# Projecting the first attention head's values inside the mLSTM stage, into a buffer that outlives it

**Profile.** One profiled execution on the slowest core, in us unless ns is written; L12 is line 12 of the kernel. 1 busy time (PEld: TensorE's weight loads), 2 busy tenths in 40 slices (PEclk: granted clock), 3 DMA queues, 4 the chain that ended last, 5 costly groups with the idle time before them and its releaser, 6 DMA issues. The chain is left out here.

```text
span 1540.8 us, 34592 instructions; the slowest of 8 cores (1526.9 to 1540.8 us)
## 1 busy us (share of the span) xinstructions
PE 1364.1 (89%) x11336; PEld 775.6 (50%) x11336; DVE 849.8 (55%) x2188; ACT 948.0 (62%) x1554; POOL 332.3 (22%) x464
## 2 busy tenths in 40 slices
PE   3777699978599999899998999989997899999997
PEld 2444355544355565555655556555564344444453
DVE  2988389999644432553335532355323555666664
ACT  4776477755436777677775767757687444444442
POOL 6652088877600001000010000010001100000000
PEclk9988699998699999999999999999999899999999
DMA  9971000033000003000030000030003713334423
GB/s 201 230 155 39 1 1 2 2 28 29 1 1 2 1 2 29 2 1 2 2 29 1 2 2 1 1 29 2 1 2 29 123 42 112 106 126 137 137 83 110
DMA packets 72572, 69.66 MB, mean 45 GB/s; under 512 B 30288, under 2 KB 64208, under 8 KB 72400
## 3 DMA queue, kind: packets, MB, share of 16 engines
q1 hardware_dynamic: 39120, 52.34, 10.9%
q0 software_dynamic: 33280, 15.10, 9.1%
HBM read 65.75 MB, written 16.78 MB: 54 GB/s over the span
## 5 line engine op out<-in xcount | busy, mean ns | idle before, releaser
L1104 ACT ACTIVATE pt<-psw 128x1024 bf16<-128x1024 f32 (+1 forms) x576 | 510.2, 966 | 180.9 <-PE psw L1042 176.8
L1059 PE MATMUL psw<-V,pt 128*128 128x129 bf16 x4224 | 343.9, 222 | 12.0 <-DVE osb L1157 6.4
L1059 PEld LDWEIGHTS psw<-V,pt 128*128 128x128 bf16 x4224 | 242.4, 98 | 136.7 <-issue 131.6
L1042 PE MATMUL psw<-qd,shared 64*128 64x512 bf16 (+3 forms) x1152 | 215.0, 367 | 6.5 <-ACT pt L1104 3.1
L1020 PE MATMUL psw<-hT,shared 128*128 128x512 bf16 x768 | 185.0, 386 | 10.2 <-POOL V L991 6.5
L994 POOL TENSOR_TENSOR dsm<-dsm,dmhalf 128x4 f32<-128x4 f32 x32 | 32.3, 1010 | 728.4 <-DVE dsm L1184 728.4
L367 PE MATMUL psw<-hT,wm_bf 128*128 128x512 bf16 x512 | 137.5, 417 | 7.4 <-ACT zs L629 3.6
L1345 PE MATMUL psw<-hT,shared 128*128 128x512 bf16 x512 | 123.5, 386 | 2.2 <-PEq L935 1.3
L1020 PEld LDWEIGHTS psw<-hT,shared 128*128 128x128 bf16 x768 | 71.8, 99 | 85.0 <-issue 18.0
L1042 PEld LDWEIGHTS psw<-qd,shared 64*128 64x128 bf16 x1152 | 59.7, 92 | 98.5 <-issue 51.8
L1214 DVE TENSOR_TENSOR pt<-pt,mask_bf 128x256 bf16<-128x256 bf16 x128 | 36.8, 289 | 103.1 <-ACT pt L1104 101.9
(11 more groups left out here) (202 smaller groups left out, 2134.7 us busy)
## 6 DMA issues: line engine op xcount, KB each, us to landing
hT<-x SPq DMA_DIRECT2D x32, 512.0 KB, 5.8
out<-hT SPq DMA_DIRECT2D x32, 512.0 KB, 3.3
shared<-w_in POOLq DMA_DIRECT2D x24, 256.0 KB, 7.4
kT<-x SPq DMA_DIRECT2D x9, 512.0 KB, 6.7
zs<-x SPq DMA_DIRECT2D x8, 512.0 KB, 6.5
scr<-x SPq DMA_DIRECT2D x8, 512.0 KB, 6.2
vc<-x SPq DMA_DIRECT2D x7, 512.0 KB, 5.0
shared<-w_kv POOLq DMA_DIRECT2D x8, 256.0 KB, 9.0
```

Source lines behind the costliest of these rows:

```text
L1042: x = pe.matmul(pair(s)[:, m, f:512], lhsT=keys(h, kb * 128, 128)[r, :], rhs=qdb[(8 * h + g) % NQ][r, f:512], start=True, stop=True, skip_ ...
L1059: x = pe.matmul(ps[4 + a // 3][:, (a % 3) * 129:(a % 3 + 1) * 129], lhsT=ptb[s % NP][:, m, t * 128:(t + 1) * 128], rhs=V1b[h % 2][:, kb, : ...
L1104: act.activation(out=ptb[s % NP][:, :, f:512], in_=pair(s)[:, :, f:512], func=AF.Exp).then_inc(d_exp, 1)
```

**Timings so far.**

| | us |
|---|---|
| median of 3 runs | 1545.32 |
| range | 1540.52 to 1600.23 |
| the profiled execution's own time | 1542.33 |
| its span, slowest core | 1540.8 |
| spans of the other cores | 1526.9 to 1540.0 |
| TensorE matmuls busy | 1364.1 (89%) |
| ScalarE busy | 948.0 (62%) |
| VectorE busy | 849.8 (55%) |
| GpSimd busy | 332.3 (22%) |

**Reference program.**

```python
h = rmsnorm(x, norm_g)
x_m, o_m, z_m, q_d, k_d, v_d, z_d, q_c, z_c = split(h @ w_in)
# mLSTM: causal conv + SiLU, q/k/v per head, gates, chunks of 128 with a carried state
h_t = mlstm_chunkwise(q, k, v, i_pre, f_pre)
y_m = (head_layernorm(sigmoid(o_m) * h_t) + skip_m * x_cv) * silu(z_m)
# differential attention: two causal softmaxes per head over 64-wide halves
od = rmsnorm((p[:, :, 0] - lam * p[:, :, 1]) @ v_d) * (1 - lam_init)
y_d = od * silu(z_d)
# cross-attention to 256 memory rows
y_c = (softmax(q_c @ km.T) @ vm) * silu(z_c)
out = rmsnorm(x + concat(y_m, y_d, y_c) @ w_out, final_g)
```

**Modification.**

`V1_0`, the buffer of the even heads' values, becomes a buffer of the whole program. The eight value projections of head 0 are taken out of the attention stage (three of the twelve at its start, five in its loop; the other jobs keep their places) and put behind the mLSTM's last four chunks: one each at the end of chunks 28 and 29, and three each at the end of chunks 30 and 31. On TensorE they stand behind the transposes of the chunk before (`back(c - 1)`) and ahead of the next chunk's work. They take turns in the three rotating banks, and ScalarE evacuates them (in the attention stage VectorE did). The mLSTM's two `kT` buffers, which served as scratch, are gone and their uses lie in `V1_0`; the tail's second and third `yc` lie there too.

```diff
+        V1_0 = sbuf(top, "V1_0", [128, 32 * 129], BF16)
...
     l_yt, l_bk, l_sc = sem("l_yt"), sem("l_bk"), sem("l_sc")
 
 
+    DV_AT = {c: {NT - 4: [0], NT - 3: [1], NT - 2: [2, 3, 4], NT - 1: [5, 6, 7]}.get(c, []) for c in range(NT)}
+
+
     order = []
     for i in range(LAST):
         if i < NU:
...
             order += [("q", c + 5)]
         if c < NT - 2:
             order += [(n, c + 2) for n in ("k", "v", "z", "o")]
+        order += [("dv", b) for b in DV_AT[c]]
     use = {kind: u for u, kind in enumerate(order)}
 
     def bank(kind):
...
         Wt = sbuf(es, "Wt", [128, 2, 128], F32)
 
         qTb = [wm_bf[:, 4 * i:4 * i + 4, 0:512] for i in range(2)]
-        kTb = [sbuf(es, "kT%d" % i, [128, 4, 512], BF16) for i in range(2)]
+        V1v = V1_0[:].rearrange("p (t x) -> p t x", x=129)
         zsb = [sbuf(es, "zs%d" % i, [128, 4, 512], BF16) for i in range(2)]
-        wT = kTb[0][:].rearrange("p h t -> p (h t)")[:, 0:1536].rearrange("p (i e) -> p i e", e=128)
+        wT = V1_0[:, 0:1536].rearrange("p (i e) -> p i e", e=128)
         caccb = [zsb[0][:].rearrange("p h t -> p (h t)").bitcast(F32)[:, 512 * i:512 * (i + 1)] for i in range(2)]
         scr = sbuf(es, "scr", [128, 4, 512], BF16)
         ktb = [scr[:, i, :].rearrange("p (h d) -> p h d", d=128) for i in range(2)]
...
 
         ssb = sbuf(es, "ssb", [128, 16], F32)
         junk = gsc[:, 0:512].bitcast(BF16)
-        xtb = [t[:].rearrange("p h t -> p (h t)").bitcast(F32) for t in (kTb[1], zsb[1], scr)] + [vc[:, 0:2048].bitcast(F32)]
+        xtb = ([V1_0[:, 2048:4096].bitcast(F32)] + [t[:].rearrange("p h t -> p (h t)").bitcast(F32) for t in (zsb[1], scr)]
+               + [vc[:, 0:2048].bitcast(F32)])
         xnb = [t[:].rearrange("p h d -> p (h d)").bitcast(BF16) for t in hsb]
         memT = xmy[:, 0, CX + 2048:CX + 4096].rearrange("p (c t) -> p c t", t=256)
 
...
                         m = pe.matmul(o[:, h * 128:(h + 1) * 128], lhsT=src, rhs=ident_bf[:] if j == 1 else wqkv[:, j, h, :],
                                       start=True, stop=True, skip_group_check=True)
                     m.then_inc(m_rot, 1)
+
+            def attention_values(b):
+
+                if b == 0:
+                    pe.wait_ge(d_w[0][2], 16)
+                o = take(("dv", b))
+                for tt in range(4):
+                    for d in range(8):
+                        m = pe.matmul(o[:, tt * 128:(tt + 1) * 128], lhsT=hT[:, d, tok(4 * b + tt)],
+                                      rhs=diff_weights(shared, 0, 2)[:, d, :], start=d == 0, stop=d == 7, skip_group_check=True)
+                m.then_inc(m_rot, 1)
 
             def scores(c):
                 if c % 4 == 0:
...
                     front_out(c + 2)
                 if c >= 1:
                     back(c - 1)
+                for b in DV_AT[c]:
+                    attention_values(b)
             back(NT - 1)
 
         @block.scalar
...
                 if c < NT - 2:
                     front_gate(c + 2)
                     front_out(c + 2)
-            norm(NT - 1)
+                if c == NT - 1:
+                    norm(NT - 1)
+                for b in DV_AT[c]:
+                    act.wait_ge(m_rot, use[("dv", b)] + 1)
+                    act.copy(out=V1v[:, 4 * b:4 * b + 4, 0:128],
+                             in_=bank(("dv", b))[:].rearrange("p (t d) -> p t d", d=128)).then_inc(freed(("dv", b)), 1)
 
         @block.vector
         def _(dve):
...
     NDIAG = [sum(kb >= 4 * g for h, g, kb in STEPS[:i]) for i in range(NS + 1)]
     JOBS = [(h, b, j) for h in range(NH) for b in range(NB) for j in range(4)]
 
-    JOB_AT = {(9 * (i - NPRO)) // 2: i for i in range(NPRO, len(JOBS))}
+    def made(i):
+
+        return JOBS[i][0] == 0 and JOBS[i][2] == 2
+
+
+    JOB_AT = {(9 * (i - NPRO)) // 2: i for i in range(NPRO, len(JOBS)) if not made(i)}
     TURN = LA + 7
     TURN_AT = {e + TURN: n for n, e in enumerate(END)}
     LASTIT = NS + TURN + 2
 
-    uses = [("job", i, (7, 0, 1, 2, 3)[i % 5]) for i in range(NPRO)]
+    uses = [("job", i, (7, 0, 1, 2, 3)[i % 5]) for i in range(NPRO) if not made(i)]
     for s in range(LASTIT):
         if s in TURN_AT:
             uses.append(("turn", TURN_AT[s], 7))
...
         lamt = sbuf(es, "lamt", [128, 8], F32)
         j64 = sbuf(es, "j64", [128, 64], F32)
         qdb = [sbuf(es, "qd%d" % i, [128, 512], BF16) for i in range(NQ)]
-        V1b = [sbuf(es, "V1_%d" % i, [128, 32, 129], BF16) for i in range(2)]
+        V1b = [V1_0[:].rearrange("p (t x) -> p t x", x=129), sbuf(es, "V1_1", [128, 32, 129], BF16)]
         ptb = [sbuf(es, "pt%d" % i, [128, 2, 512], BF16) for i in range(NP)]
         osb = sbuf(es, "osb", [128, 8, 129], F32)
         odb = sbuf(es, "odb", [128, 4, 128], F32)
...
                     pe.wait_ge(d_mask, NDIAG[s] + 1)
                 else:
                     pe.wait_ge(d_exp, s + 1)
-                if kb == 0:
+                if kb == 0 and h >= 1:
                     ready("job", 32 * h + 4 * g + 2)
                 for a in range(2 * (cut(s) // 128), 8):
                     if kb == 0 and n >= 1 and a % 3 == 0:
...
 
             pe.wait_ge(d_init, 1)
             for i in range(NPRO):
-                project(i)
+                if not made(i):
+                    project(i)
             for s in range(LASTIT):
                 if s < NS:
                     scores(s)
...
 
             ends = {e: n for n, e in enumerate(END)}
             for i in range(NPRO):
-                evacuate(i)
+                if not made(i):
+                    evacuate(i)
             for s in range(LASTIT):
                 if LA <= s < NS + LA:
                     h, g, kb = STEPS[s - LA]
...
 
     with ExitStack() as es, nc.Block() as block:
         wob = sbuf(es, "wo", [128, 4, D], BF16)
-        ycb = [sbuf(es, "yc%d" % i, [128, 4, 512], BF16) for i in range(3)]
+        ycb = ([sbuf(es, "yc0", [128, 4, 512], BF16)]
+               + [spare[:, 2048 * i:2048 * (i + 1)].rearrange("p (h t) -> p h t", t=512) for i in range(2)])
         qcb = [sbuf(es, "qc%d" % i, [128, 512], BF16) for i in range(2)]
         thb = sbuf(es, "th", [128, 512], F32)
         pb = [sbuf(es, "pc%d" % i, [128, 4, 256], BF16) for i in range(2)]
```

More of the change, by code:

```diff
@@ L75, in build_nc @@
                     cstt, part, (mask_bf, ident_bf), (kmT, vm1), xmy, hT, wm_bf,
-                    shared, d_w)
+                    shared, d_w, V1_0)
         wm_cm.__exit__(None, None, None)
@@ L79, in build_nc @@
         diff_stage(nc, sbuf, sem, ps, psw, win_v, part, mask_bf, ident_bf, hT, ydT,
-                   shared, d_w, c_w)
+                   shared, d_w, c_w, V1_0)
         tail_stage(nc, sbuf, sem, ps, psw, (win_v, wout_v, fg_d, x_d, out_d), ident_bf, hT, kmT, vm1, xmy[:, :, 4:4 + S_LEN], ydT,
-                   cstt, shared, c_w, o_w)
+                   cstt, shared, c_w, o_w, V1_0)
     return nc
@@ L99, in mlstm_stage @@
 def mlstm_stage(nc, sbuf, sem, ps, psw, consts_d, weights_d, rows_d, cstt, part, small_bf, mem_kv, xmy, hT, wm_bf,
-                shared, d_w):
+                shared, d_w, V1_0):
     cst_d, par_d = consts_d
@@ L894, in diff_stage @@
 def diff_stage(nc, sbuf, sem, ps, psw, win_v, part, mask_bf, ident_bf, hT, ydT,
-               shared, d_w, c_w):
+               shared, d_w, c_w, V1_0):
     d_init, d_lam, d_lam_a = sem("d_init"), sem("d_lam"), sem("d_lam_a")
@@ L1225, in _, with tail_stage @@
                     normalise(ends[s - LA - 4])
-def tail_stage(nc, sbuf, sem, ps, psw, dram, ident_bf, hT, kmT, vm1, ymT, ydT, cstt, shared, c_w, o_w):
+def tail_stage(nc, sbuf, sem, ps, psw, dram, ident_bf, hT, kmT, vm1, ymT, ydT, cstt, shared, c_w, o_w, spare):
     win_v, wout_v, fg_d, x_d, out_d = dram
```

**Estimate beforehand.** TensorE was taken to bound the attention, a chain of small steps over all engines the last two mLSTM chunks. 15.6 us less and 10.5 more gave about 5 us gained from 1545: 1540 us, range 1530 to 1550.

**Outcome.** New time over old: 0.9963, so close to no change.

The changed kernel takes 0.9963 of the time before, with a 95% interval of 0.9949 to 0.9977: about 5.7 us less of 1545 (0.0037 x 1545). Its profiled execution took 1535.1 us, with a span of 1533.6 us on the slowest core and 1525.3 to 1533.0 us on the others. All ratios compare undisturbed runs; in the others the cores of one die or of both ran at a lower granted clock.

A forecast was written before the change was run, and what follows sets the result against it.

The forecast's parts named there:

- About 5 us gained ... within 2% 0.93: Whole kernel: 15.6 us less and 10.5 more, from 1545 to 1540 us; chance 0.93 of staying within 2%.
- five from its loop: all on the path: Attention loop: five value projections of about 1.95 us leave TensorE's critical path, giving back 9.8 us.
- The three at the stage's start: Attention stage's start: three value projections of about 1.95 us each leave it, 5.9 us less.
- The stage's end 10.5 us later: End of the mLSTM stage: the eight projections added there make it end about 10.5 us later.
- The two projections behind chunks 28 and 29: mLSTM chunks 28 and 29: each 1.95 us projection fills 0.8 us of slack and pushes the rest, 2.4 us in all.
- The three ahead of the last chunk's attention: Behind chunk 29's transposes: three projections push the chain by 5.9 us at full clock, about 2.5 more for the 0.5 clock.
- nothing held before: Last mLSTM chunk's attention: previously unheld, so three projections ahead of it push the chain by their own length.
- The other three hide under the last chunk's chain: End of the mLSTM stage: the last three projections hide except for about 0.5 us, against which half clock ends sooner.
- the half clock as a price on the first group alone: Three projections ahead of the last chunk's attention: 0.5 clock adds about 2.5 us and recovers only while they run.
- The slow start of the attention stays: Between the stages and behind: the idle 6.55 us and the slow start, 16 matmuls in 6.43 us, stay as they are.

**Why the prediction was right in its sum and wrong in its terms.**

The change takes 0.9963 of the time before (0.9949 to 0.9977), about 5.7 us less; 1540 us had been forecast, 5 us less. The main cause is TensorE's work: eight projections of 32 matmuls leave a stage that TensorE bounds, which shortens it by 12.5 us (its start from 25.4 to 19.7, its loop from 742.7 to 735.9), and they enter a stage end where six of them do not fit into TensorE's waits, which lengthens it by 7.7 us (232.6 to 240.3; from the attention of chunk 28 on, 33.9 to 41.8). With the projections left out altogether the attention was as short (20.2 and 736.2 us) and the mLSTM stage as long as before (233.2). With only the buffers moved the time was 0.9996 of before, so the buffers have no part in it.

That the sum came out is luck. The prediction put the gain 3.1 us too high (15.6, measured 12.5) and the cost 2.8 us too high (10.5, measured 7.7), and the two errors cancelled.

- **"About 5 us gained ... within 2% 0.93": a change treated as no difference, and that failed.** The time did stay within 2%. But that band reaches six times as far as the sum, and the time moved clear of the spread of repeated runs: the interval ends at 0.9977. A sum of 5 us gained is a forecast of faster, by a third of a per cent, and should be stated as one.
- **"five from its loop: all on the path": the step of the gain that failed.** The term for the loop was 9.8 us, five jobs of 1.95; it measured 6.8. A projection takes 1.79 us from its first matmul to the next instruction's (388.72 to 390.51 us in the changed kernel). Busy time over count, 0.061 us a matmul, had the pipelined end of each group of 32 in it. The Trainium skill, in "TensorE: Matmul & The Clock Gate", section "Wait — 56ns, not 53.3ns?", states 55.6 ns from start to start for 128 columns at the full clock; 32 of these are 1.78 us by an estimate from that page, and the trace agrees with 1.79. Five of them are 8.9 us. The five steps that lost a job became 8.2 us shorter on the core looked at: in one of them the time between two exponentials fell from 2.59 to 0.90 us, about the length of an exponential on ScalarE, so that little more could be gained there. Of these 8.2 that core kept 6.4 to the loop's end; the rest came back in small waits. The three at the stage's start gave 5.7 us, 5.9 forecast.
- **The stage's end 10.5 us later: too much, and for a reason that holds in part.** The two projections behind chunks 28 and 29 cost 1.7 us, 2.4 forecast: the mechanism, filling a wait of TensorE and pushing the rest, was right, but each is 1.79 us and not 1.95 long, and the wait that it fills is about 0.9 us from start to start, not 0.8. The three ahead of the last chunk's attention (the middle three in what follows) took 7.0 us, 8.4 forecast, and were paid nearly in full at that point, as the prediction said. It put this down to what "nothing held before", the last chunk's attention. With these three moved behind that attention and the state update the stage still took 5.7 us more than before from chunk 28's attention on, against 7.9 in the change: the place is worth 2.1 us. Most of the rest is the amount. Between the transposes of chunk 29 and those of chunk 31 the chain through the other engines needs 9.2 to 9.7 us, while TensorE was given six projections, 10.7 us at full clock, on top of its own work. It took 15.9 us in the change and 13.8 with the order turned round (medians of the cores).
- **"The other three hide under the last chunk's chain" but for 0.5 us: wrong, and worse where the clock is down.** In the change the last transposes came 5.83 us behind those of the chunk before, not 4.41: 1.4 us more, with the clock at 1.00 (2.4 GHz) on seven of the eight cores. With the middle three back in the attention stage the last three took 7.2 to 7.9 us instead of 5.5, since the granted clock was 0.50 (1.2 GHz) in the first half of them or more; the stage was still 238.9 us long, and the whole gain was lost in the noise (0.9990, 0.9972 to 1.0008). In the change the middle three run ahead of them, and the clock rises to 1.00 while they run. The prediction had seen the half clock as a price on the first group alone.
- **What the placing cost is shown by the same work placed otherwise.** With one projection in each of TensorE's first two waits, two ahead of the last transposes and two behind them, where the change of stages leaves TensorE idle, the stage took 234.2 us, 1.6 more than before (1.3 from chunk 28's attention on), and the kernel 0.9916 (0.9883 to 0.9949). So more than 6 of the 7.7 us are not the price of the work but of six projections inside a stretch that has room for three.
- **The slow start of the attention stays: right.** Its first stretch had a granted clock of 0.51, behind 6.54 us of idle, much as before (0.55, behind 6.55).

Open: how much of the stage's length without the middle three is the clock and how much the length of three projections was not separated by a run. As an estimate from the lengths above, of its 5.4 us over before 1.7 are the first two projections, 1.4 the last three at full clock (5.83 less 4.41 us) and about 2.1 the half clock (7.97 us between the last transposes, the median, less 5.83). One projection put into the wait ahead of the transposes of chunk 29 was to hold the clock up for the last three; it held it at 1.00 through that wait, but the next wait, of 3.5 us, was left open, and the clock fell there.

**What to carry to other kernels.**

Idle time of an engine inside a chain comes in pieces, each ended by another engine: work moved there is free only if each part of it stands just ahead of the instruction that waits, and is no longer than that wait; count the waits one by one, not their sum, and look at the idle time between two stages too. Price a moved job by its length from start to start at full clock on both sides, and in the stage that loses it subtract no more than down to the pace of the next engine. A gain that adds up to a third of a per cent is a gain: ask whether the repeats can tell it from nothing, and say so.

**What the runs showed of the hardware.**

- In this stage's end TensorE's clock falls to a half after short waits: 0.50 behind waits of 2.63 and 2.81 us with the middle three projections back in the attention stage, 0.55 and then 0.50 around one of 3.54 us with one projection in the wait before it. With projections in the waits, none of which was then longer than 1.60 us up to the last transposes, it stayed at 1.00 on all eight cores. A group of 96 matmuls of 128 columns took 5.52 us where the clock was 1.00, and 7.17 to 7.87 us on the eight cores without the middle three.
- The length of a wait alone did not decide. In the change seven cores lost the full clock around a wait of 2.63 to 2.67 us, and 96 matmuls behind it took 6.43 to 7.15 us; core 7, with 2.64 us, stayed at 1.00 and took 5.52.
- With the projections placed in the waits, the idle time between the stages was 2.98 to 3.35 us in place of 6.5 to 6.9. On four cores the clock stayed at 1.00 into the attention, and that stage's start took 17.7 us; on the other four it fell, and the start took 19.0 to 19.4. Cores 1 and 4 stand on different sides with the same 2.99 us.
